# Restaging a hybrid decoder layer: decay rows, gated-delta query statistics and two sums moved between engines

## The chip, the cores and the metric

One Trainium2 chip, one core. The metric is the device time of one launch in microseconds (us), lower is better; the median of the runs counts. The core has a matrix engine (PE; PEld is its weight load), a vector engine (DVE), an activation engine (ACT), a general engine (POOL) and a queue engine for transfers (SP). Each engine goes through its own instructions in the order in which they were written and waits on semaphores for the others.

## What is computed

Two layers (DEPTH 2, D 1024) of a hybrid decoder for 256 prompt tokens and 8 sample tokens, in float32:

```
h = x + 0.5 * SwiGLU_1(RMSNorm(x))
p = RMSNorm(h) @ w_in      # attn q|k|v, delta q,k,v, z, beta, alpha, gates
A: sliding-window attention on q, k, v -> @ w_attn_o
B: gated DeltaNet: conv(4)+SiLU on delta q,k,v; l2norm of q and k;
   beta = sigmoid(.), g = -exp(A_log)*softplus(alpha + dt_bias)
   chunked delta rule, gated RMSNorm, -> @ w_dn_o
h = h + (sigmoid(gate_a)*A + sigmoid(gate_d)*B) @ w_out
y = h + 0.5 * SwiGLU_2(RMSNorm(h))
```

In the chunked delta rule of a chunk of 128 tokens and 4 heads, `decay = exp(G_i - G_j)` on and below the diagonal, `A = beta * (k k^T) * decay` below it, `(I + A)` is solved against the values and keys, and `qk = (q k^T) * decay` enters the output. The l2 norms of q and k need the sum of squares over the 128 elements of each head.

## The kernel before

A float32 product is made from high and low halves: `product` (L329 to L334) issues three matmuls for each 128x128 weight tile, high x high, high x low and low x high, over 264 columns (256 prompt and 8 sample tokens). Weights arrive in 1 MB units over SP's queue into a ring of three slots; ACT casts the high half (`split_head`, L308), DVE subtracts it for the low half (`split_tail`, L313).

A layer is a first FFN, the mix, and a second FFN. The mix begins with one small unit for beta and alpha (`pe_ba_product`, 8 weight tiles of 72 columns, so 24 matmuls) and then computes 38 tiles of `w_in` of 24 matmuls each (`pe_win`). Tile i needs the bank that DVE's evacuation of tile i-2 (`dve_evac`, L766) has freed. All other work of the mix hangs on these tiles: it is written into numbered slots, slot 2i in the middle of tile i and slot 2i+1 behind it, with one list for each engine (`pe_slot`, `dve_slot`, `act_slot`, `pool_slot`). That order is written by hand. On DVE each tile runs its slot 2i, the evacuation, half a weight split, the three remaining taps of a convolution (`dve_conv`, L870) and its slot 2i+1. On ACT it runs a whole weight cast at even i, slot 2i, the first tap (L877) and slot 2i+1.

The work the change touches, with its slots before:

- beta and alpha: the scale, three turns (slot 4), then `dve_ba`, `dve_ba_beta`, `dve_ba_decay` on DVE (slots 5 to 8) and Exp, Ln on ACT (slots 5 to 9). Statistics of the norm: `dve_factor` behind a weight split, `pe_spread` in the middle of tile 1, then a copy to `rs` that every evacuation multiplies by (L361).
- decay of chunk 0: `dve_decay_lhs` (slot 10, L1013) writes four pieces on DVE, `pe_decay` one 512-column product (slot 13, L1031), ACT takes Exp (L1036), DVE multiplies by the triangle (`dve_decay`, slot 14, L1040). Chunk 1 has the pieces from ACT (L1022), and the triangle in slot 28.
- keys: `pe_k_turn` (L1047) turns both chunks in slot 13 after the SiLU (L934, slot 11); ACT squares and sums them (L959); DVE `dve_stats` in slot 17, POOL's power, `dve_k_factor` in slot 18; `dve_A` (L1079) in slot 20 for chunk 0, 31 for chunk 1.
- the exchange through DRAM for the solve: ACT issues the store of A (`act_A_out`, L1100, slot 22, ahead of the square for the key's rope, `act_k_sq`, L1382), POOL loads the diagonal blocks, solves them (L1122, L1126) and stores the inverse (L1135), ACT loads it back (`act_T_in`, L1140, slot 36). Levels Y, Z, U (`pe_Y` L1153, `pe_Z` L1174) then combine the blocks from slot 39 on; DVE masks the Y result (`dve_Y`, L1161).
- delta queries: ACT squares the silu'd queries (L925), and PE sums them over the partitions with one-column products into a bank (`pe_stats`, L945, four of them ahead of each half of tile 15, two chunks); DVE `dve_stats` slot 31, POOL's power, `dve_q_factor` slot 33, then `dve_qk` (L1212) in slots 33 and 35.
- the output: `act_u0` (L1239, slot 57) and `act_u1` (slot 60) stand behind the softmax work of the same slot on ACT; `act_onorm` (L1312, slot 62) takes eight squares, each with its sum; `act_pv` (L1650) copies a softmax for PE.

The line that sets the tile order is

```
for i in range(W_IN_TILES):
    if i == 0:
        pe_win(L, 0, lambda: None)
    else:
        pe_win(L, i, lambda: (pe_spread(L, 1) if i == 1 else None, pe_slot(L, 2 * i)))
    pe_slot(L, 2 * i + 1)
```

Of the kernel before, what the change touches and what calls it, by code (L numbers as in the profile page):

```python
# [13 lines left out]
P = 128  # L14
# [203 lines left out]
def build(nc, stream, xT, params, consts, outs, ins, plan):  # L218

    ctx = ExitStack()  # L220
    with ctx:
# [80 lines left out]

        def split_head(L, u, r, use):

            nc.scalar.wait_ge(w_loaded[r], L * (16 * UNITS // RING) + (use * 16 + 16))
            nc.scalar.wait_ge(w_used.sem, w_used.at(L, u - 2))
            n = used_tiles(u) if isinstance(u, int) else UT
            nc.scalar.copy(slot(whi, r, 0, n), slot(raw, r, 0, n)).then_inc(w_head.sem, 1)  # L308
# [7 lines left out]
        def split_whole(L, u, r):  # L316

            n = used_tiles(u) if isinstance(u, int) else UT
            split_tail(L, u, r, 0, n).then_inc(w_tail.sem, 1)
# [314 lines left out]
        kdb, hbs, rq2, btk, kss = place("kdb", 8), place("hbs", 8), place("rq2", 8), place("btk", 8), place("kss", 8)  # L634
        dx, abc = place("dx", 64), place("abc", 64)
# [94 lines left out]
        def pe_win(L, i, mid):  # L730
# [55 lines left out]
        def dve_ba(L):  # L786
# [4 lines left out]
            VE.tensor_copy(bt[0:FULL, 16:24], BA_[0:FULL, 2 * FULL:2 * FULL + 8]).then_inc(v_ba.sem, v_ba.mark("bt2"))  # L791
# [125 lines left out]
        def act_conv_sq(L, g):  # L917
# [6 lines left out]
            if grp == "q":  # L924
                SE.activation(sq4, cv[:, cv_off(grp):cv_off(grp) + 4 * N], ACT.Square).then_inc(a_conv.sem, a_conv.mark("sq", grp))  # L925
# [12 lines left out]
        def pe_stats(L, n):  # L938

            c, h = n // 4, n % 4  # L940
            s3 = sq4.rearrange("p (h t) -> p h t", h=4)
            if n == 0:
                TE.wait_ge(a_conv.sem, a_conv.at(L, "sq", "q"))
                TE.wait_ge(v_at.sem, v_at.at(L, "kT"))
            TE.matmul(B7[:, 440 + n:441 + n], s3[:, h, tok(c)], one_col, start=True, stop=True)  # L945
            if n == 7:
                pe_stats_sample(L, "q")

        def pe_stats_sample(L, grp):
            o = {"k": 408, "q": 448}[grp]  # L950
            TE.wait_ge(a_conv.sem, a_conv.at(L, "sq sample", grp))
            TE.matmul(B7[0:FULL, o:o + 1], osq[:, :], one_col, start=True,
                      stop=True).then_inc(pe_dn.sem, pe_dn.mark("stats", grp))

        def act_k_stats(L):
            for c in range(2):
                SE.wait_ge(pe_dn.sem, pe_dn.at(L, "k tok", c))
                for h in range(H):
                    SE.activation(hs(M[0][("T", "U")[c]], h), hs(CB[c][0], h), ACT.Square,  # L959
                                  accum_out=kss[:, 4 * c + h:4 * c + h + 1]).then_inc(a_dn.sem, a_dn.mark("kss", c, h))  # L960

        def dve_stats(L, grp):
            o = {"k": 0, "q": 40}[grp]
            VE.wait_ge(pe_dn.sem, pe_dn.at(L, "stats", grp))
            if grp == "k":
                VE.wait_ge(a_dn.sem, a_dn.at(L, "kss", 1, 3))
            VE.tensor_scalar(st[:, o:o + 8], kss[:, :] if grp == "k" else B7[:, 440:448], 1.0, 4 * EPS, ALU.mult,
                             ALU.add).then_inc(v_dn.sem, v_dn.mark("ss", grp))
            VE.tensor_scalar(st[0:32, o + 8:o + 9], B7[0:32, 408 + o:409 + o], 1.0, 4 * EPS, ALU.mult,
# [41 lines left out]
        def dve_decay_lhs(L, c):  # L1011
            for h in range(H):
                VE.tensor_scalar(hs(M[c]["B"], h), con[:, K_LE:K_LE + P], g_[:, 4 * c + h:4 * c + h + 1], None,  # L1013
                                 ALU.mult).then_inc(v_dn.sem, v_dn.mark("tg", c, h))

        def act_decay_lhs(L, c):
            SE.wait_ge(a_conv.sem, a_conv.at(L, "stage", LAST_IN_CRAW))
            SE.wait_ge(g_mix.sem, g_mix.at(L, "conv", LAST_IN_CRAW))
            SE.wait_ge(v_conv.sem, v_conv.at(L, "tap3", 4 * LAST_IN_CRAW + 3))
# [5 lines left out]
        def pe_decay(L, c):  # L1025

            if c:
                TE.wait_ge(a_dn.sem, a_dn.at(L, "tg", c, 3))
            else:
                TE.wait_ge(v_dn.sem, v_dn.at(L, "tg", c, 3))  # L1030
            TE.matmul(CB[c][1][:, :], con[:, K_GT:K_GT + P], M[c]["B"][:, :], start=True,  # L1031
                      stop=True).then_inc(pe_dn.sem, pe_dn.mark("D", c))
# [5 lines left out]
        def dve_decay(L, c):  # L1038
            VE.wait_ge(a_dn.sem, a_dn.at(L, "E", c))
# [34 lines left out]
        def dve_A(L, c):  # L1074
            VE.wait_ge(pe_dn.sem, pe_dn.at(L, "kk", c))
            VE.wait_ge(v_dn.sem, v_dn.at(L, "E", c))
# [61 lines left out]
        def act_T_in(L, c):  # L1138
            SE.wait_ge(d_tout[c].sem, d_tout[c].at(L, 16))
            SE.dma_start(M[c]["TU"][:, :].rearrange("p (h d) -> p h d", h=H), matrices(t_dram, c, 2)).then_inc(d_tin[c].sem, 16)  # L1140
# [68 lines left out]
        def dve_qk(L, c):  # L1209
            VE.wait_ge(pe_dn.sem, pe_dn.at(L, "qk", c))  # L1210
            for h in range(H):
# [96 lines left out]
        def act_onorm(L, c):  # L1308

            SE.wait_ge(v_dn.sem, v_dn.at(L, "o", c))  # L1310
            for h in range(H):
                SE.activation(hs(M[0][("T", "Y")[c]], h), hs(M[c]["B"], h), ACT.Square,  # L1312
                              accum_out=oss[:, 4 * c + h:4 * c + h + 1]).then_inc(a_dn.sem, a_dn.mark("oss", c, h))
# [1346 lines left out]
```

## Time and profile before

| quantity | value |
|---|---|
| time, median of 3 runs | 1263.11 us (1262.42 to 1264.95) |
| time of the profiled execution | 1265.03 us |
| its span | 1263.2 us |
| mean granted clock of PE | 0.995 |
| PE busy | 1234.0 us, 98% |
| DVE busy | 896.8 us, 71% |
| ACT busy | 584.6 us, 46% |
| POOL busy | 109.7 us, 9% |

The span is what the profiler saw from the first to the last instruction; the time of the same execution lies 1.8 us above it. Starts of instructions are counted from the span's start. The second layer repeats the first 623.2 us later.

### The profile page before, as it was taken

To read this page: it belongs to the slowest core of one execution; us is meant where nothing else is said; L and a number is where in the kernel's file an instruction comes from. 1 tells how busy PE (TensorE), PEld (TensorE's weight loads), DVE (VectorE), ACT (ScalarE), POOL (GpSimd) and SP (SyncE) were. 2 spreads that over 40 slices of the span, in tenths; PEclk is the share of its full clock that TensorE was granted. 3 is DMA by queue.
4 is the path that set the end of the run, shared out by engine and by line. 5 is a ranking of instruction groups with operands and counts; after the bars stand their busy time and mean duration, and the time that the engine had idled before them with its cause. 6 is when DMAs were issued, how large, how long until landed. Compare 5 with 4: busy or idle time off the path is not lost.

```text
span 1263.2 us, 25531 instructions
## 1 busy us (share of the span) xinstructions
PE 1234.0 (98%) x10118; PEld 1219.9 (97%) x10118; DVE 896.8 (71%) x1587; ACT 584.6 (46%) x839; POOL 109.7 (9%) x201
## 2 busy tenths in 40 slices
PE   6999999999999999999999999999999999999999
PEld 6999999889999999999999999999899999999999
DVE  6777655868659877775567776568775798777755
ACT  5444443633446444443444444445444465444443
POOL 1000001066000000000000001001740000000000
PEclk9999999989999999999999999999999999999999
DMA  7455756444334555545545556555333345545555
GB/s 273 169 199 172 259 200 236 175 145 148 134 109 146 196 187 184 188 171 202 194 166 200 173 193 209 199 196 176 123 132 134 109 171 197 197 170 191 175 200 167
DMA packets 38883, 226.20 MB, mean 179 GB/s; under 512 B 4761, under 2 KB 10209, under 8 KB 13569
## 3 DMA queue, kind: packets, MB, share of 16 engines
q1 hardware_dynamic: 29088, 205.19, 46.6%
q10 hardware_dynamic: 8896, 16.37, 3.7%
q0 software_dynamic: 832, 3.72, 0.9%
q8 instruction: 45, 0.74, 0.2%
q14 instruction: 22, 0.17, 0.0%
HBM read 216.69 MB, written 10.85 MB: 180 GB/s over the span
## 4 chain that ended last, share of the span: by engine, by line
PE 81%; DVE 7%; ACT 5%; DMA 3%; POOL 3%; issue 2%; ACTq 0%; DVEq 0%; SPq 0%
PE bank L332 25%; PE bank L333 24%; PE bank L334 24%; DVE wlo L313 2%; ACT whi L308 2%; POOL dinv L1126 1%; POOL dtmp L1122 1%; DVE cv L870 1%; DMA a_dram<-m1B 1%; PE bank L1047 1%; PE bank L1153 1%; DMA dblk<-a_dram 1%; DMA a_dram<-m0B 1%; DMA x<-xT 1%; PE bank L1733 0%
## 5 line engine op out<-in xcount | busy, mean ns | idle before, releaser
L332 PE MATMUL bank<-xh,whi 128*128 128x264 f32 x2032 | 592.7, 292 | 11.8 <-DVE xl L2584 9.0
L333 PE MATMUL bank<-xl,whi 128*128 128x264 f32 x2032 | 578.0, 284 | 0.0
L334 PE MATMUL bank<-xh,wlo 128*128 128x264 f32 x2032 | 577.6, 284 | 0.0
L313 DVE TENSOR_TENSOR wlo<-raw,whi 128x2048 fp32r<-128x2048 f32 (+2 forms) x248 | 437.2, 1768 | 34.3 <-ACT whi L308 33.0
L332 PEld LDWEIGHTS bank<-xh,whi 128*128 128x128 f32 x2032 | 385.1, 190 | 14.4 <-DVE wlo L2577 8.9
L333 PEld LDWEIGHTS bank<-xl,whi 128*128 128x128 f32 x2032 | 385.2, 190 | 0.4
L334 PEld LDWEIGHTS bank<-xh,wlo 128*128 128x128 f32 x2032 | 383.2, 189 | 0.0
L308 ACT CAST whi<-raw 128x2048 fp32r<-128x2048 f32 (+1 forms) x191 | 354.9, 1859 | 26.6 <-PE bank L334 21.5
L332 PE MATMUL bank<-hh,whi 128*128 128x264 f32 x704 | 200.4, 285 | 0.0
L334 PE MATMUL bank<-hh,wlo 128*128 128x264 f32 x704 | 199.8, 284 | 0.0
L333 PE MATMUL bank<-hl,whi 128*128 128x264 f32 x704 | 199.3, 283 | 0.0
L334 PEld LDWEIGHTS bank<-hh,wlo 128*128 128x128 f32 x704 | 132.8, 189 | 0.0
L333 PEld LDWEIGHTS bank<-hl,whi 128*128 128x128 f32 x704 | 132.5, 188 | 0.0
L332 PEld LDWEIGHTS bank<-hh,whi 128*128 128x128 f32 x704 | 132.4, 188 | 0.0
L518 ACT CAST hh<-tbuf 128x264 f32 (+1 forms) x88 | 36.4, 413 | 203.0 <-DVE tbuf L458 203.0
L399 ACT ACTIVATE xh<-x,par 128x264 fp32r<-128x264 f32 x48 | 24.8, 517 | 154.7 <-DVE x L383 154.7
L456 DVE TENSOR_TENSOR gbuf<-tbuf,bank 128x264 f32<-128x264 f32 x88 | 37.7, 429 | 71.7 <-PE bank L334 68.8
L452 DVE SCALAR_TENSOR_TENSOR tbuf<-tbuf,gbuf 128x264 f32<-128x264 f32 x88 | 38.1, 433 | 47.1 <-ACT tbuf L516 47.1
L383 DVE SCALAR_TENSOR_TENSOR x<-bank,x 128x264 f32<-128x264 f32 x48 | 20.6, 430 | 67.5 <-PE bank L334 67.2
L516 ACT ACTIVATE tbuf<-gbuf 128x264 f32<-128x264 f32 x88 | 37.3, 424 | 63.5 <-DVE gbuf L481 63.5
L366 POOL TENSOR_TENSOR rst<-var,mhalf 88x3 f32<-88x3 f32 x6 | 7.3, 1209 | 461.5 <-DVE var L355 461.5
L388 DVE SCALAR_TENSOR_TENSOR xl<-x,par,xh 128x264 fp32r<-128x264 f32 x48 | 23.7, 494 | 28.1 <-ACT xh L399 28.1
(388 smaller groups left out, 1355.3 us busy)
## 6 DMA issues: line engine op xcount, KB each, us to landing
raw<-stream SPq DMA_DIRECT2D x193, 1024.0 KB, 4.8
states<-states ACTq DMA_DIRECT2D x4, 1024.0 KB, 5.0
out_dns<-states ACTq DMA_DIRECT2D x8, 512.0 KB, 3.0
raw<-stream SPq DMA_DIRECT2D x2, 512.0 KB, 6.6
t_dram<-pair POOLq DMA_DIRECT2D x2, 512.0 KB, 6.0
kc<-kct ACTq DMA_DIRECT2D x2, 512.0 KB, 6.2
vc<-vct ACTq DMA_DIRECT2D x2, 512.0 KB, 8.2
m0TU<-t_dram ACTq DMA_DIRECT2D x2, 512.0 KB, 3.7
```

Source lines behind the costliest of these rows:

```text
L308: nc.scalar.copy(slot(whi, r, 0, n), slot(raw, r, 0, n)).then_inc(w_head.sem, 1)
L313: return nc.vector.tensor_tensor(slot(wlo, r, lo, hi), slot(raw, r, lo, hi), slot(whi, r, lo, hi).bitcast(F32), ALU.subtract)
L332: nc.tensor.matmul(out, wh, mh, start=start, stop=False)
L333: nc.tensor.matmul(out, wh, ml, start=False, stop=False)
L334: return nc.tensor.matmul(out, wl, mh, start=False, stop=stop)
L383: nc.vector.scalar_tensor_tensor(out=tile_of(x, m), in0=bank[:, 0:N], scalar=scale, in1=tile_of(x, m), op0=ALU.mult, op1=ALU.add).then_inc ...
L388: nc.vector.scalar_tensor_tensor(out=tile_of(xl, m), in0=tile_of(x, m), scalar=par[:, col + m:col + m + 1], in1=tile_of(xh, m).bitcast(F32 ...
L399: nc.scalar.activation(tile_of(xh, m), tile_of(x, m), ACT.Copy, scale=par[:, col + m:col + m + 1]).then_inc(xh_done.sem, 1)
L452: nc.vector.scalar_tensor_tensor(out=t, in0=t, scalar=1.0, in1=g, op0=ALU.add, op1=ALU.mult).then_inc(glu_a.sem, 1)
L456: nc.vector.tensor_tensor(g, t, banks[2 * j + 1][:, 0:N], ALU.mult).then_inc(glu_free.sem, 1)
L516: nc.scalar.activation(tile_of(tbuf, j), tile_of(gbuf, j), ACT.Tanh, scale=0.5).then_inc(glu_t.sem, 1)
L518: nc.scalar.copy(hh_tile(f), tile_of(tbuf, j)).then_inc(glu_hh.sem, 1)
```

## The change

Six edits in the mix, in both layers:

1. Beta and alpha: ACT and DVE write the high and the low half of the 8 columns side by side into one 72-column operand, so each weight tile takes two matmuls in place of three, and `dve_ba` adds the halves after the turn. Their weight split touches 72 and 8 columns.
2. `dve_factor` stands ahead of the weight split, `pe_spread` behind tile 0; the taps of convolution tile 3 move from behind tile 3 to behind tile 4 on DVE.
3. Decay: both chunks' pieces come from ACT, the product is four of 128 columns, chunk 0 moves to slot 14 on PE; the key turn moves from slot 13 to 15, and what hangs on it one or two slots later on ACT, DVE and POOL (statistics 17 to 18, factor 18 to 19, `dve_A` of chunk 0 20 to 21). The triangle is left out of the factor for A and applied ahead of the query products (slots 24 and 32).
4. Delta queries: no squares over the partitions and no one-column products. PE turns both chunks (slot 33, 8 transposes), ACT squares each chunk whole (slot 34), DVE sums over the elements (`tensor_reduce`, slot 36), POOL's power moves to slot 42 and `dve_q_factor` to slot 45.
5. ACT's `act_u0`, `act_S1`, `act_u1` and the first `act_onorm` stand ahead of the softmax work of their slot; the first `act_onorm` moves from slot 62 to slot 60.
6. `act_onorm` takes one whole square for each chunk, and DVE sums it (`dve_onorm_sum`, slots 61 and 63).

```diff
@@ beta and alpha
-                mm = product(banks[7][:, 0:N], U_BA % RING, k, tile_of(xh, k), tile_of(xl, k), k == 0, k == KT - 1)
+                both = slot(whi, U_BA % RING, k, k + 1)[:, 0:BA_COLS]
+                TE.matmul(banks[7][0:BA_COLS, 0:N], both, tile_of(xh, k), start=k == 0, stop=False)
+                mm = TE.matmul(banks[7][0:BA_COLS, 0:N], both, tile_of(xl, k), start=False, stop=k == KT - 1)
@@ queries
-                    if i == 15:
-                        pe_stats(L, n)
...
-                SE.activation(sq4, cv[:, cv_off(grp):cv_off(grp) + 4 * N], ACT.Square).then_inc(a_conv.sem, a_conv.mark("sq", grp))
...
+        def act_q_squares(L, c):
+            SE.wait_ge(pe_dn.sem, pe_dn.at(L, "q tok", c))
+            SE.activation(q_squares(c), CB[1][c][:, :], ACT.Square).then_inc(a_dn.sem, a_dn.mark("q squares", c))
+
+        def dve_q_squares(L, c):
+            VE.wait_ge(a_dn.sem, a_dn.at(L, "q squares", c))
+            VE.tensor_reduce(qss[:, 4 * c:4 * c + 4], hd4(q_squares(c)), AX.X, ALU.add).then_inc(v_dn.sem, v_dn.mark("q sum", c))
+
+        def pe_q_turn(L, c):
+            if c:
+                TE.wait_ge(v_dn.sem, v_dn.at(L, "A", 1, 3))
+            else:
+                TE.wait_ge(a_dn.sem, a_dn.at(L, "K", 1))
+            pe_turn(L, c, lambda h: cvt("q", h)[:, tok(c)], CB[1][c], "q tok", (v_conv, ("silu", 1)))
@@ decay
-            TE.matmul(CB[c][1][:, :], con[:, K_GT:K_GT + P], M[c]["B"][:, :], start=True,
-                      stop=True).then_inc(pe_dn.sem, pe_dn.mark("D", c))
+            TE.wait_ge(a_dn.sem, a_dn.at(L, "tg", c, 3))
+            for h in range(H):
+                mm = TE.matmul(hs(CB[c][1], h), con[:, K_GT:K_GT + P], hs(M[c]["B"], h), start=True, stop=True)
+            mm.then_inc(pe_dn.sem, pe_dn.mark("D", c))
...
         def dve_decay(L, c):
-            VE.wait_ge(a_dn.sem, a_dn.at(L, "E", c))
+            VE.wait_ge(v_dn.sem, v_dn.at(L, "A", c, 3))
@@ output norm
-            for h in range(H):
-                SE.activation(hs(M[0][("T", "Y")[c]], h), hs(M[c]["B"], h), ACT.Square,
-                              accum_out=oss[:, 4 * c + h:4 * c + h + 1]).then_inc(a_dn.sem, a_dn.mark("oss", c, h))
+            SE.activation(M[0]["T"] if c == 0 else hd4(M[0]["Y"][:, :]), hd4(M[c]["B"][:, :]),
+                          ACT.Square).then_inc(a_dn.sem, a_dn.mark("osq", c))
+
+        def dve_onorm_sum(L, c):
+            VE.wait_ge(a_dn.sem, a_dn.at(L, "osq", c))
+            VE.tensor_reduce(oss[:, 4 * c:4 * c + 4], M[0]["T"] if c == 0 else hd4(M[0]["Y"][:, :]), AX.X,
+                             ALU.add).then_inc(v_dn.sem, v_dn.mark("oss", c))
@@ slots of PE
-            if s == 13:
+            if s == 14:
                 pe_decay(L, 0)
+            if s == 15:
                 pe_k_turn(L, 0)
                 pe_k_turn(L, 1)
...
+            if s == 33:
+                pe_q_turn(L, 0)
+                pe_q_turn(L, 1)
@@ slots of DVE
-            if s == 20:
+            if s == 21:
                 dve_A(L, 0)
@@ tiles on DVE
-                if i < 4:
+                if i < 3:
                     dve_conv(L, i)
+                elif i == 4:
+                    dve_conv(L, 3)
```

## Rows read from the trace of the kernel before

**Rows 1.** The page, part 1: busy time, share of the span, instructions.
```profile
PE 1234.0 (98%) x10118; PEld 1219.9 (97%) x10118; DVE 896.8 (71%) x1587; ACT 584.6 (46%) x839; POOL 109.7 (9%) x201
```

**Rows 2.** Whom PE waited for: line, releaser; us in total, times, longest.
```profile
PE bank L945 <- ACT gt L925: 3.2, 2, 1.6
PE bank L1047 <- DVE cv L934: 3.0, 2, 1.5
PE bank L1244 <- ACT m0K L1239: 2.4, 2, 1.2
...
PE bank L332 <- DVE craw L766: 1.1, 2, 0.5
...
PE bank L1656 <- ACT smx L1650: 0.8, 2, 0.4
```

**Rows 3.** PE in order of time: start, duration, instruction, idle time before it.
```profile
208.12 0.28 PE L332 MATMUL bank<-xh,whi 128*128 128x264 f32 x1
...
211.03 0.56 PE L349 MATMUL bank<-con,acc 128*88 128x1 f32 x6
...
236.57 1.09 PE L1047 MATMUL bank<-con,cv 128*128 128x128 f32 x8 [1.52 <-DVE cv L934]
237.42 0.36 PE L332 MATMUL bank<-xh,whi 128*128 128x264 f32 x1
```

**Rows 4.** DVE in order of time around tile 11.
```profile
250.59 1.12 DVE L1079 SCALAR_TENSOR_TENSOR m0B<-bank,btk,m0P 128x128 f32<-128x128 f32 x4
251.62 0.42 DVE L766 TENSOR_TENSOR z<-bank,rs 128x264 f32<-128x264 f32 x1
251.96 1.21 DVE L313 TENSOR_TENSOR wlo<-raw,whi 128x1024 fp32r<-128x1024 f32 x1
253.09 1.52 DVE L870 SCALAR_TENSOR_TENSOR cv<-craw,par,cv 128x256 f32<-128x256 f32 x3
```

**Rows 5.** ACT in order of time in the same stretch; ACTq issues DMAs.
```profile
251.74 0.40 ACTq L1100 DMA_DIRECT2D a_dram<-m0B  x1
252.18 0.43 ACT L1382 ACTIVATE gt<-ak 128x264 f32<-128x264 f32 x1 [0.43 <-DVE z L766]
```

**Rows 6.** PE in order of time after tile 11.
```profile
253.97 0.61 PE L1386 MATMUL bank<-ak,con 128*128 128x264 f32 x2
```

**Rows 7.** PE in order of time around tile 15.
```profile
267.43 1.45 PE L945 MATMUL bank<-con,gt 128*128 128x1 f32 x8 [1.62 <-ACT gt L925]
...
271.52 1.91 PE L1206 MATMUL bank<-cv 128*128 128x128 f32 x8
...
277.31 0.28 PE L332 MATMUL bank<-xh,whi 128*128 128x264 f32 x1
```

**Rows 8.** Stretches: length, busy per engine (instructions), granted clock, DMA share, GB/s.
```profile
237.00:242.00 5.00, 5.00 (x46) 5.00 (x43) 4.39 (x7) 3.37 (x19) 0.00 (x0) 1.00 0.49 197
267.00:275.00 8.00, 7.57 (x39) 7.60 (x39) 3.17 (x6) 1.20 (x4) 6.51 (x20) 0.57 0.06 22
892.00:896.00 4.00, 4.00 (x23) 4.00 (x23) 1.35 (x3) 0.00 (x0) 3.22 (x11) 0.57 0.00 0
```

**Rows 9.** DVE in order of time, tiles 15 to 20.
```profile
277.51 0.43 DVE L766 TENSOR_TENSOR crawv<-bank,rs 128x264 f32<-128x264 f32 x1 [7.27 <-PE bank L334]
...
294.13 0.41 DVE L1161 TENSOR_TENSOR m0Y<-bank,con 128x256 f32<-128x256 f32 x1
```

**Rows 10.** Two lines' instructions: duration in ns, least/median/most.
```profile
L1629 DVE TENSOR_REDUCE mx<-smx x32: 274/342/409, 330.3 to 1003.4; 128x1 f32<-128x128 f32 x16, 128x1 f32<-128x256 f32 x16
...
L1040 DVE TENSOR_TENSOR m1P<-m1P,con x2: 691/692/692, 266.2 to 889.4; 128x512 f32<-128x512 f32 x2
```

**Rows 11.** POOL's hand-over of the first solve, in order of time.
```profile
276.77 0.82 POOL L1135 DMA_DIRECT2D t_dram<-dinv  x1 [0.63 <-POOL dinv L1129]
```

**Rows 12.** The page, part 6: KB each, us from issue to landing.
```profile
m0TU<-t_dram ACTq DMA_DIRECT2D x2, 512.0 KB, 3.7
```

**Rows 13.** ACT in order of time: the third activation of the convolution.
```profile
306.57 1.08 ACT L914 ACTIVATE gt<-cv 128x1056 f32<-128x1056 f32 x1 [6.38 <-POOL cv L905]
```

More of the change, by code:

```diff
@@ L300, in build, with ba_cols @@
         y_out = ctx.enter_context(nc.semaphore("y_out"))
+        BA_COLS = 72
+        def ba_cols(t, r, lo, hi):
+            return slot(t, r, 0, KT).rearrange("p (k m) -> p k m", k=KT)[:, :, lo:hi]
         def split_head(L, u, r, use):
@@ L306, in split_head @@
             nc.scalar.wait_ge(w_used.sem, w_used.at(L, u - 2))
+            if isinstance(u, int) and u % UNITS == U_BA:
+                nc.scalar.copy(ba_cols(whi, r, 0, BA_COLS), ba_cols(raw, r, 0, BA_COLS)).then_inc(w_head.sem, 1)
+                return
             n = used_tiles(u) if isinstance(u, int) else UT
@@ L316, in split_whole @@
         def split_whole(L, u, r):
+            if isinstance(u, int) and u % UNITS == U_BA:
+                nc.vector.wait_ge(w_head.sem, w_head.at(L, u + 1))
+                nc.vector.tensor_tensor(ba_cols(whi, r, 8, 16), ba_cols(raw, r, 0, 8), ba_cols(whi, r, 0, 8).bitcast(F32),
+                                        ALU.subtract).then_inc(w_tail.sem, 1)
+                return
             n = used_tiles(u) if isinstance(u, int) else UT
@@ L634, in build @@
         kdb, hbs, rq2, btk, kss = place("kdb", 8), place("hbs", 8), place("rq2", 8), place("btk", 8), place("kss", 8)
+        qss = place("qss", 8)
         dx, abc = place("dx", 64), place("abc", 64)
@@ L951, in pe_stats_sample, with act_k_stats @@
             TE.wait_ge(a_conv.sem, a_conv.at(L, "sq sample", grp))
+            if grp == "q":
+                TE.wait_ge(v_at.sem, v_at.at(L, "kT"))
             TE.matmul(B7[0:FULL, o:o + 1], osq[:, :], one_col, start=True,
                       stop=True).then_inc(pe_dn.sem, pe_dn.mark("stats", grp))
-        def act_k_stats(L):
-            for c in range(2):
-                SE.wait_ge(pe_dn.sem, pe_dn.at(L, "k tok", c))
-                for h in range(H):
-                    SE.activation(hs(M[0][("T", "U")[c]], h), hs(CB[c][0], h), ACT.Square,
-                                  accum_out=kss[:, 4 * c + h:4 * c + h + 1]).then_inc(a_dn.sem, a_dn.mark("kss", c, h))
+        def act_k_stats(L, c):
+            SE.wait_ge(pe_dn.sem, pe_dn.at(L, "k tok", c))
+            for h in range(H):
+                SE.activation(hs(M[0][("T", "U")[c]], h), hs(CB[c][0], h), ACT.Square,
+                              accum_out=kss[:, 4 * c + h:4 * c + h + 1]).then_inc(a_dn.sem, a_dn.mark("kss", c, h))
@@ L1008, in dve_sample_kq @@
                                     op1=ALU.mult).then_inc(v_dn.sem, v_dn.mark("sample", grp))
[L1011 to L1014, printed above, removed]
         def act_decay_lhs(L, c):
-            SE.wait_ge(a_conv.sem, a_conv.at(L, "stage", LAST_IN_CRAW))
-            SE.wait_ge(g_mix.sem, g_mix.at(L, "conv", LAST_IN_CRAW))
-            SE.wait_ge(v_conv.sem, v_conv.at(L, "tap3", 4 * LAST_IN_CRAW + 3))
+            if c:
+                SE.wait_ge(a_conv.sem, a_conv.at(L, "stage", LAST_IN_CRAW))
+                SE.wait_ge(g_mix.sem, g_mix.at(L, "conv", LAST_IN_CRAW))
+                SE.wait_ge(v_conv.sem, v_conv.at(L, "tap3", 4 * LAST_IN_CRAW + 3))
             SE.wait_ge(v_ba.sem, v_ba.at(L, "g"))
@@ L1025, in pe_decay @@
         def pe_decay(L, c):
[L1027 to L1030, printed above, removed]
-            TE.matmul(CB[c][1][:, :], con[:, K_GT:K_GT + P], M[c]["B"][:, :], start=True,
-                      stop=True).then_inc(pe_dn.sem, pe_dn.mark("D", c))
+            TE.wait_ge(a_dn.sem, a_dn.at(L, "tg", c, 3))
+            for h in range(H):
+                mm = TE.matmul(hs(CB[c][1], h), con[:, K_GT:K_GT + P], hs(M[c]["B"], h), start=True, stop=True)
+            mm.then_inc(pe_dn.sem, pe_dn.mark("D", c))
         def act_decay(L, c):
@@ L1139, in act_T_in @@
             SE.wait_ge(d_tout[c].sem, d_tout[c].at(L, 16))
+            if c:
+                SE.wait_ge(v_dn.sem, v_dn.at(L, "q sum", 1))
             SE.dma_start(M[c]["TU"][:, :].rearrange("p (h d) -> p h d", h=H), matrices(t_dram, c, 2)).then_inc(d_tin[c].sem, 16)
@@ L2181, in act_slot @@
                 act_conv_sq(L, 0)
+            if s == 14:
                 act_decay(L, 0)
-                act_k_stats(L)
-            if s == 19:
+            if s == 15:
+                act_k_stats(L, 0)
+            if s == 16:
+                act_k_stats(L, 1)
+            if s == 20:
                 act_decays(L)
@@ L2203, in act_slot @@
                 act_conv_out(L)
+            if s == 57:
+                act_u0(L)
+            if s == 58:
+                act_S1(L)
+            if s == 60:
+                act_u1(L)
+                act_onorm(L, 0)
+            if s == 62:
+                act_onorm(L, 1)
             for p in range(4):
@@ L2217, in act_slot @@
                 act_states_in(L, 0)
-            if s == 57:
-                act_u0(L)
-            if s == 58:
-                act_S1(L)
-            if s == 60:
-                act_u1(L)
             if s == 61:
                 act_states_in(L, 1)
-            if s == 62:
-                act_onorm(L, 0)
-                act_onorm(L, 1)
             if s == 66:
```

84 lines of the change are left out of this document (50 added, 34 removed).

## The prediction

> **What bounds the kernel now.** I read the busy table first: PE is busy for 1234 us of a span of 1263 [rows 1]. A faster DVE or ACT is therefore worth nothing unless PE waits for it, and PE can only win by having fewer instructions, fewer waits or a higher clock. So the next view was the list of whom PE waits for [rows 2]. Each row there with a count of 2 is one wait per layer, and those the change touches come to 1.6 + 1.5 + 1.2 + 0.5 + 0.4 = 5.2 us a layer. The third view was the granted clock by stretches [rows 8]. PE runs at 2.4 GHz nearly everywhere, but behind the wait for the query squares and the one-column products that follow it [rows 7] the mean falls to 0.57 over 8 us in the first layer and over 4 us in the second; most of that is at the lower level, 1.2 GHz. Lost time is the stretch times one minus the mean: 8 x 0.43 = 3.4 us and 4 x 0.43 = 1.7 us. Last I read the engines in order of time, to see what is late next once a wait goes. A saving on PE at any tile moves everything behind it, up to the next place where another engine ends the wait.
>
> **Up to tile 8: beta and alpha, key turn.** The 24 matmuls for beta and alpha run from 208.12 to 211.03, 0.121 us each [rows 3]. Eight fewer are worth 0.97; because these products also follow the activations' low halves piece by piece, which bounds the gain below by 0, I take 0.8. The earlier copy of the norm factor and the taps moved behind tile 4 remove the evacuation wait of 0.5 [rows 2]; the two small additions on DVE in slot 5 are bounded by 0 and 0.4 and lie under the next product. The key turn moves from behind tile 6 to behind tile 7, so its wait of 1.52 for the SiLU goes [rows 3], with some 0.4 of gaps around the large decay product. In exchange tile 7 meets DVE, which now carries the taps of convolution tile 3 late (1.52, [rows 4]) in front of the evacuation of tile 5. A cost between 0 and the 1.5 that it replaces; I take 0.7, because ACT's cast also stands in that chain. The four decay products instead of one are worth 0 to 0.2; I take 0.1. Sum at tile 8: -0.8 - 0.5 - 1.9 + 0.7 - 0.1 = -2.6. The second chunk's decay adds -0.1 at tile 15.
>
> **Tile 11: a new wait.** `dve_A` of chunk 0 moves from ahead of tile 10's evacuation to behind it. It is 1.12 [rows 4] and now stands behind the evacuation (0.34 to the next start), the half split (1.13) and three taps (1.44). ACT's store of A waits for it, and queued on ACT behind the store (0.40) is the square for the key's rope (0.43) [rows 5]. PE needs that square about 0.5 after it reaches the rope product behind tile 11 [rows 6]. Counted from the start of tile 11: 0.2 until the evacuation starts + 0.34 + 1.13 + 1.44 + 1.12 = 4.2, with store and square and about 0.1 of hand-over 5.2. PE is there after 24 x 0.121 = 2.9, plus 0.5 = 3.4. So PE waits 1.8 where it waits for nothing now. What stands behind that on ACT, a first tap and a cast, has slack. Gain left at tile 12: 2.6 - 1.8 = 0.8; the bounds are 0 and 2.6 for the wait's cost. At tile 15: 0.9.
>
> **Tile 15: the query statistics.** The tile starts, by its wait, at 267.43 - 1.62 = 265.81 and the next tile at 277.31 [rows 7], 11.5 us. Without the wait, without the sixteen records of one-column products and at the full clock it is 24 x 0.121 = 2.9 and the two groups of eight key and query products. At the lower level the first took 1.91, so both take some 1.7 at the full clock. With 0.1 of switching that is 4.7: a gain of 6.8. In the second layer the clock costs 1.7 less [rows 8], so 5.1. At tile 16 the gain is then 7.7 and 6.0.
>
> **Added behind it.** PE gets eight transposes in slot 33: as the key's turn, 0.85 from start to start [rows 3]. DVE gets two sums over 512 elements. The rows have sums over 128 elements in 0.274 and over 256 in 0.409 [rows 10], 1.05 ns for each further element, so 0.68 each. It also gets the triangle of chunk 1, 0.69 [rows 10], and loses 0.3 with the query factor. That would be hidden, were DVE not busy without a gap from the evacuation of tile 15 at 277.51 to the end of the Y mask at 294.54, 17.0 us [rows 9]. With 1.4 + 0.7 - 0.3 it is 18.8. Tile 16 starts at 269.6 after the change and that evacuation 0.2 later, so the mask ends at 288.6, 5.9 earlier. PE's part until there is shorter by only the transposes, so DVE, not PE, sets the Z product. In the second layer its evacuation moves by 6.0, less 1.8: 4.2. The ends are 0 (no DVE work added on the path) and the full 1.8. I take 5.9 and 4.2.
>
> **POOL.** The third SiLU's activation waits for POOL until 306.57 [rows 13], since POOL has the second solve ahead of it, and that solve moves less than PE does: bounds 0 and 0.8. I take 0.4 lost in the first layer, 0 in the second.
>
> **The output.** With `act_u0` ahead of the exponentials the 1.2 wait of the state product goes [rows 2]; with the eight squares off ACT the 0.4 wait for the softmax copy goes. `act_u1` and the first whole square now stand ahead of another softmax copy of slot 61. By the 0.43 of 264 columns [rows 5] each is at most 0.86, so the new wait lies between 0 and 1.0; I take 0.4. The two sums on DVE (0.68 each) lie where it has gaps around the scores; without that cover they cost 1.4 a layer.
>
> **Sum.** First layer: -5.9 + 0.4 - 1.2 - 0.4 + 0.4 = -6.7. Second: -4.2 - 1.2 - 0.4 + 0.4 = -5.4. Together -12.1. The profiled execution took 1265.0 (span 1263.2, 1.8 around it), 1.9 above the median of 1263.11; from it the sum gives 1252.9, from the median 1251.0. The changed kernel is measured by a median, so I take 1251.5, near the latter. About 2.5 us, 0.2%, is what a measurement here can tell from no change.
>
> **Rivals.**
>
> *The clock falls behind the new wait at tile 11.* Against it: the key turn in the trace has a wait of 1.52 followed by eight transposes [rows 3], and the 5 us after it stayed at 1.00 [rows 8]. For it: the new wait is followed by two-column products, and the fall that the trace does show came after a wait of the same size and thin products. Price: 1.7 to 3.4 a layer, as [rows 8], part of it handed back where DVE sets the pace. Time 1253 to 1258.
> The Trainium skill ("TensorE: Matmul & The Clock Gate", Part 4) says that transposes do not count as activity for the clock like matmuls. This would speak against moving the key turn and adding a query turn; the stretch behind the key turn shows no fall here.
>
> *The wait at tile 11 does not arise*, because DVE has the taps done earlier than I count. Then 1.8 a layer stay: 1247.9.
>
> *The returned solve holds PE.* POOL hands over the first solve at 276.77 [rows 11]; this depends on A, which does not get earlier. Landing in DRAM and the load back of 3.7 [rows 12] follow. At present PE's Y product comes late enough; some 6 us earlier it may not. For it: 276.77 + 0.8 + two landings of about 3.7 is 285, and Y stands near 285 after the change. Against it: DVE is late there too, so only the excess counts. Price 0 to 2 a layer: up to 1255.5.
>
> *No net change.* Wait and DVE work give back all: this needs 12 us of new waits, against some 10 us if each upper bound above holds in full (tile 7 1.6, tile 11 1.6, POOL 1.2, output 1.2, the solve 4).
>
> *Slower.* The clock stays at the lower level from the wait at tile 11 on, fed by the query's transposes. Each us at 1.2 GHz costs 0.5. To be slower by 2.5 the two layers must lose 14.6 us more, that is 15 us at the lower level in each, tile 12 to past tile 16. The longest stretch in the trace was 7 to 8 us, and it ended by itself under product tiles [rows 8]. At 20 us in each it would be 1271.
>
> **Chances.** Forecast as it stands, with its bounds, 0.50; clock falls 0.17; no wait at tile 11 0.12; the solve holds PE 0.10; no net change 0.05; slower 0.06. Faster by over 0.2% in the first four: 0.89; within 0.2%: 0.05; slower: 0.06. The range reaches from the case with no wait at tile 11 and DVE's 1.8 hidden in both layers (1251.5 - 3.6 - 3.6 = 1244.3, of which I take 1245) to the end of the clock's case, 1258.
>
> **What the changed profile would show.** PE's list no longer has the query squares, the SiLU ahead of the key turn, or the state product, 2 lines of 3 us and one of 2.4. A new row of about 2 x 1.8 stands at the key rope's statistics behind ACT's square; another of some 2 x 0.7 at an evacuation before tile 8. The clock is 1.00 from tile 12 to 17 in both layers. The Z product of slot 40 waits for DVE, which is without a gap from tile 15 on. A softmax copy shows 2 x 0.4. Wrong would be: no wait at tile 11 with a larger gain, a clock below 0.9 between tiles 11 and 17, or a wait of Y for the load of the solve.

## Result, and the profile after

The changed kernel takes 1256.17 us in the median of 19 runs (1252.99 to 1262.59), the kernel before 1262.53 of 19 (1259.5 to 1264.95). The ratio of the means is 0.9959 with a 95% interval of 0.9946 to 0.9971: faster by 0.4%, less than half of the 0.9% that was forecast (1251.5, a gain of 11.6 us). By the medians the gain is 6.4. The measured time lies in the stated range, the size of the gain was wrong.

The profiled execution took 1254.93 us (span 1253.1), 10.1 less than that of before. So the two profiles nearly show the forecast's 12.1, while the medians show 6.4. Part of the 10.1 isn't the change's. In the profiled execution of before the clock fell once more, in the first FFN, which the change doesn't touch (PE's wait there, then the stretch with the granted clock, the figure before the last two):

```profile
23.69 0.60 PE L349 MATMUL bank<-con,acc 128*88 128x1 f32 x6 [1.45 <-DVE acc L2598]
25.00:29.00 4.00, 4.00 (x24) 4.00 (x23) 2.00 (x1) 0.00 (x0) 4.00 (x3) 0.57 0.20 39
```

That cost 1.7 us. In the profile of the changed kernel the wait is 1.39 and the clock stays at 1.00; its mix begins 0.9 earlier (207.18 against 208.12).

What differs between executions of one kernel is the granted clock. Two figures for each execution take it apart: the loss to the clock, (1 - mean granted clock) x span, and the time at full clock, which is the rest. The clock is given to three digits, so one execution's loss is known to about 0.6 us.

| kernel | executions | loss to the clock, mean | time at full clock, mean | executions with a clock of 0.999 or more |
|---|---|---|---|---|
| before | 59 | 3.3 us | 1259.2 us | 21 |
| changed | 25 | 5.8 us | 1251.2 us | 2 |

(The 59 are those that ran beside the experiments below; the 25 are the 19 and six of the first experiment.) At full clock the change gains 8.0 us. The clock takes 2.5 of them back. The forecast had the clock give 5.1. The 59 ran in four groups, each on another chip, with mean losses of 2.5 to 4.0; so a difference of 1.5 in the loss between two groups says little.

Part 1 of the page of the changed kernel, as in [rows 1]:

```profile
PE 1226.5 (98%) x10110; PEld 1214.8 (97%) x10110; DVE 900.8 (72%) x1591; ACT 584.7 (47%) x821; POOL 112.6 (9%) x201
```

Whom PE waited for in it, the rows that answer to [rows 2]:

```profile
PE bank L1421 <- ACT gt L1414: 3.4, 2, 1.7
PE bank L345 <- DVE craw L778: 2.6, 2, 1.8
PE bank L1201 <- DVE m0Y L1188: 1.6, 4, 0.6
...
PE bank L1688 <- ACT smx L1682: 0.5, 2, 0.3
```

The waits for the query squares, for the SiLU ahead of the key turn and for `act_u0` are gone. New are the key rope's statistics (L1421) behind ACT's square, 1.7 in each layer, the evacuation at tile 7, and the Z product behind DVE's mask (L1201). The same in order of time, PE of both layers, start, duration and idle time:

```profile
232.65 0.39 PE L345 MATMUL bank<-xh,whi 128*128 128x264 f32 x1 [1.80 <-DVE craw L778]
...
254.88 0.74 PE L1421 MATMUL bank<-con,gt 128*128 128x2 f32 x6 [1.68 <-ACT gt L1414]
...
850.16 0.39 PE L345 MATMUL bank<-xh,whi 128*128 128x264 f32 x1 [0.85 <-DVE craw L778]
...
870.88 0.74 PE L1421 MATMUL bank<-con,gt 128*128 128x2 f32 x6 [1.75 <-ACT gt L1414]
```

And the granted clock (the figure before the last two) by stretches, to be held against [rows 8]:

```profile
234.00:238.00 4.00, 4.00 (x23) 4.00 (x22) 3.55 (x6) 2.32 (x3) 0.00 (x0) 0.57 0.73 260
238.00:254.00 16.00, 15.20 (x127) 14.79 (x125) 11.14 (x27) 7.25 (x22) 1.66 (x1) 1.00 0.39 133
262.00:270.00 8.00, 8.00 (x70) 7.87 (x70) 6.30 (x11) 5.84 (x12) 6.98 (x14) 1.00 0.38 133
872.00:876.00 4.00, 4.00 (x22) 4.00 (x21) 1.72 (x4) 1.25 (x3) 3.47 (x6) 0.57 0.77 267
```

At tile 15 (262 to 270), where the clock fell before, it is 1.00. It fell instead 1.5 us behind the wait of 1.80 at tile 7 in the first layer, and 1.5 us behind the wait of 1.75 at the key rope in the second: 4 us at 0.57 each, 1.7 us lost each. Behind the same two waits' counterparts, 1.68 in the first layer and 0.85 in the second, it did not.

DVE's stretch between the evacuation of tile 15 and the Y mask, as [rows 9], and the sums by line:

```profile
271.37 0.43 DVE L778 TENSOR_TENSOR crawv<-bank,rs 128x264 f32<-128x264 f32 x1 [1.81 <-PE bank L347]
...
290.06 0.41 DVE L1188 TENSOR_TENSOR m0Y<-bank,con 128x256 f32<-128x256 f32 x1
```

```profile
L979 DVE TENSOR_REDUCE qss<-m1TU 128x4 f32<-128x512 f32 x4 | 2.5, 676 | 0.0
...
L1344 DVE TENSOR_REDUCE oss<-m0Y 128x4 f32<-128x512 f32 x2 | 1.4, 680 | 0.0
```

From 271.37 to the end of the mask at 290.47 it is 19.1 us; the forecast had 18.8, with sums of 0.68 each.

### The profile page after: what moved, and what is told of

Same layout as the page of the kernel before. It is cut to its first block, busy times and chain, and to the rows that moved or that the text cites. A ratio compares the mean times of both kernels' runs of the same rounds, so it can differ in the third digit from the quotient of the medians.

```text
span 1253.1 us, 25509 instructions
## 1 busy us (share of the span) xinstructions
PE 1226.5 (98%) x10110; PEld 1214.8 (97%) x10110; DVE 900.8 (72%) x1591; ACT 584.7 (47%) x821; POOL 112.6 (9%) x201
## 4 chain that ended last, share of the span: by engine, by line
PE 82%; DVE 11%; ACT 3%; DMA 2%; issue 2%; POOL 1%; ACTq 0%; DVEq 0%; SPq 0%; POOLq 0%
PE bank L345 25%; PE bank L346 25%; PE bank L347 25%; DVE wlo L321 3%; DMA raw<-stream 2%; DVE cv L890 1%; ACT whi L316 1%; PE bank L1201 1%; PE bank L1180 1%; DMA x<-xT 0%; PE bank L1765 0%; PE bank L1072 0%; DVE states L1881 0%; DVE gt L778 0%; PE bank L1056 0%
```

## Experiments

Each is timed beside the kernel before on the same chip. Theory A: the clock falls where PE has stood idle ahead of thin products (transposes, pieces, one or two columns), so each new wait costs its length and a chance of a fall. Theory B: it falls somewhere anyway. Theory C came up on the way: the solve's way through DRAM is next in line at the first Y product. One table of what was measured stands at the end of the section.

**The changed kernel again**, no edit.

> The changed kernel as it is, beside the others on one chip. Its profiled execution had a granted clock of 0.997 and 1254.9 us, its median over 19 executions was 1256.2. Theory A (the clock falls where PE has stood idle 1.7 to 1.8 us ahead of thin products, at tile 7 or at the key's rope): median 1256, mean clock 0.995 to 0.997, and the stretches at half clock in the new profile lie again right behind one of these two waits. Theory B (the clock falls somewhere in each execution whatever PE waits for): the same time, but the half-clock stretches lie at other places.

Median 1257.35 in six runs, clock 0.992 to 0.999. The stretches where its clock fell:

```profile
255.00:259.00 4.00, 4.00 (x23) 3.97 (x22) 1.75 (x4) 0.36 (x3) 2.59 (x6) 0.58 0.61 240
937.00:945.00 8.00, 8.00 (x45) 7.23 (x43) 3.54 (x14) 0.99 (x4) 0.00 (x0) 0.57 0.47 145
```

The first stands 2 us behind the key rope's wait at 253.00, as A says. The second stands at the Y and Z products of the second layer, with no wait over 0.6 us near; it begins 2.8 us behind the start of sixteen products of eight columns. So A is not all of it: the places change from execution to execution, and the clock falls in thin stretches without a wait too.

**The square ahead of the store of A.**

```diff
+            if s == 22:
+                act_k_sq(L)
             for c in range(2):
                 if s == (22, 32)[c]:
                     act_A_out(L, c)
-            if s == 22:
-                act_k_sq(L)
```

> The square for the key's rope goes ahead of the store of A on ACT. The two waits of 1.7 us at the key rope's statistics go under both theories. Some of it comes back at the first Y product, because the load of the solved inverse is issued at 282.1 and lands 3.8 later, at 285.9, and Y stands at 286.6 now: of 1.7 earlier about 0.7 is left in each layer. Theory B: clock as in the changed kernel, so 1.4 us less than it (1254.8). Theory A: the half-clock stretches behind this wait go too, about one of 1.7 us per execution, so 1253 and a clock higher by 0.001 to 0.002.

Median 1258.80, a miss under both theories. At full clock it is 1249.6, 1.6 less than the changed kernel as expected, but the loss to the clock is 13.5 on average, and in five of twelve executions the clock is 0.980 to 0.982. The first Y product in its profile, and the stretch behind it:

```profile
287.74 1.97 PE L1180 MATMUL bank<-m0TU,m0B 128*128 128x64 f32 x8 [3.30 <-DMA m0TU<-t_dram]
```

```profile
287.00:304.00 17.00, 16.26 (x73) 16.05 (x74) 6.86 (x16) 3.10 (x5) 11.14 (x34) 0.50 0.24 73
379.00:393.00 14.00, 14.00 (x67) 13.11 (x67) 7.93 (x21) 4.69 (x11) 0.00 (x0) 0.51 0.23 77
```

In the first layer PE now reaches Y early and stands 3.3 us until the inverse is back from DRAM. The clock fell at 287.0, still inside the wait, and 17 us ran at 0.50. This is the rival "the returned solve holds PE", at 3.3 where the expectation's figures left 1.0. In the second layer Y was not held. That this wait brought the clock down in all five of the slowest executions is not shown, since one of them was profiled.

**A back in slot 20.**

```diff
-            if s == 21:
+            if s == 20:
                 dve_A(L, 0)
```

> The A product of chunk 0 goes back ahead of tile 10's evacuation on DVE (slot 20). The 1.7 us waits go, and the store of A and the solve start some 3 us earlier relative to the tiles, so that Y isn't held. Theory B: 3.4 us less than the changed kernel (1252.8) at the same clock. Theory A: 1251, with a clock higher by 0.001 to 0.002.

Median 1253.95 in six runs, ratio 0.994 (0.9919 to 0.9961). The key rope's wait is gone, but in the first layer Y is held again:

```profile
286.68 1.97 PE L1180 MATMUL bank<-m0TU,m0B 128*128 128x64 f32 x8 [3.30 <-DMA m0TU<-t_dram]
```

```profile
286.00:294.00 8.00, 7.32 (x37) 7.32 (x38) 1.95 (x5) 2.30 (x2) 6.20 (x20) 0.57 0.33 107
```

The store of A is 5 us earlier than in the changed kernel, yet POOL asks for its blocks only 2.3 earlier (255.82 against 258.16): the key rope's power and a convolution stand ahead of it on POOL. That is not what holds Y, though. The load of the inverse was issued 2.6 earlier than in the changed kernel, but it took 7.1 us to land in place of 3.8. Here are, for this kernel and then for the changed one, the load on ACT's queue, the next 1 MB weight unit on SP's queue, and the load's time to landing:

```profile
279.50 0.40 ACTq L1167 DMA_DIRECT2D m0TU<-t_dram  x1
279.64 0.33 SPq L2528 DMA_DIRECT2D raw<-stream  x1
DMA to landing us min/median/max: 7.1/7.1/7.1
...
282.10 0.37 ACTq L1167 DMA_DIRECT2D m0TU<-t_dram  x1
283.32 0.33 SPq L2528 DMA_DIRECT2D raw<-stream  x1
DMA to landing us min/median/max: 3.8/3.8/3.8
```

With a landing of 3.8 the inverse would have been there at 283.3, and PE reached Y at 283.4. All 28 layers of the 14 profiles agree: where a weight unit was issued within 0.3 us of the load, the load took 6.6 to 7.1 and Y was held (four layers: here, the first layer with the square first, and both layers of the query edit alone below); where the next unit came 0.5 us or more behind it, the load took 3.7 to 4.3 and Y was not held by it. No run moved the weight unit alone, so that it is the cause is read from these rows and not tested.

**POOL asks for the blocks two slots earlier.** With A in slot 20:

```diff
+            if s == 23:
+                pool_A_in(L, 0)
             if s == 24:
                 pool_k(L)
...
                 c = (25, 34).index(s)
-                pool_A_in(L, c)
+                if c:
+                    pool_A_in(L, c)
```

> As the kernel with A in slot 20, and POOL issues the load of the diagonal blocks two slots earlier, ahead of the key rope's power and the convolution of the sample columns, so that its landing (2.3 to 6.4) lies beside them and the solve ends some 2.5 earlier. Y then no longer waits for the load of the inverse (3.3 us in the first layer in the profile of the kernel with A in slot 20). Both theories: 1249 to 1250 at full clock. Theory A: no wait above 1 us but the one at tile 7, loss 3 us, median 1252. Theory B: loss 5 to 6, median 1255.

> The kernel with A in slot 20 and the blocks' load two slots earlier, a second time, for more executions of it: 1248.7 and a granted clock of 1.000 in all five so far. Theory A (idle waits ahead of thin products, above all those at the key rope and at Y, bring the falls): again 0.999 to 1.000 and 1248.5 to 1249.5. Theory B (falls come anywhere, the five were luck): a clock of 0.995 to 0.997 on average, 1252 to 1255.

First time 1248.73 in five runs, ratio 0.9892 (0.9875 to 0.991), all at a clock of 1.000. Second time 1250.76 in five, ratio 0.9911 (0.9897 to 0.9926), clocks 0.999, 0.999, 0.997, 0.997 and 0.986. No wait at Y and none at the key rope. The load of the inverse now goes out 1.2 us ahead of the weight unit and lands in 3.7, so the earlier blocks and the missed weight unit are not told apart here. The first result looked like A in full; the second shows what is left. Its profile is the execution at 0.986:

```profile
369.00:383.00 14.00, 14.00 (x68) 13.11 (x67) 7.70 (x20) 4.69 (x11) 0.00 (x0) 0.51 0.23 77
990.00:1005.00 15.00, 15.00 (x76) 14.11 (x76) 8.51 (x26) 4.69 (x11) 0.00 (x0) 0.54 0.21 70
233.00:237.00 4.00, 4.00 (x24) 4.00 (x23) 3.61 (x5) 2.87 (x7) 0.00 (x0) 0.59 0.47 162
939.00:943.00 4.00, 4.00 (x23) 3.93 (x22) 0.38 (x2) 0.00 (x0) 0.00 (x0) 0.57 0.75 240
```

One fall stands behind tile 7's wait (1.81) and one behind the products of eight columns, without a wait. The two long ones lie where PE alternates three full products with two-column products against the states, without a wait over 0.2 us ahead of them.

**Taps later.** The taps of convolution tile 3 behind tile 5.

```diff
-                elif i == 4:
+                elif i == 5:
                     dve_conv(L, 3)
```

> The taps of convolution tile 3 go behind tile 5 in place of tile 4, so that the evacuation of tile 5 no longer stands behind them. The waits of 1.80 and 0.85 us at tile 7 shrink to 0.2 or less under both theories, 2.4 us. The DVE chain up to the Z product keeps its length. Theory B: 2.4 us less than the changed kernel (1253.8), same clock. Theory A: no half-clock stretch at tile 7, so 1252.5.

Median 1260.08, a miss. Tile 7's wait shrank to 0.74 and 0, but the SiLU became late for the key turn (0.9), everything up to A with it, and the key rope's wait doubled in both layers:

```profile
255.31 1.06 PE L1421 MATMUL bank<-con,gt 128*128 128x2 f32 x6 [3.35 <-ACT gt L1414]
...
875.70 0.74 PE L1421 MATMUL bank<-con,gt 128*128 128x2 f32 x6 [3.35 <-ACT gt L1414]
```

```profile
255.00:263.00 8.00, 7.69 (x39) 7.66 (x40) 4.00 (x9) 2.67 (x5) 4.79 (x10) 0.57 0.52 170
876.00:881.00 5.00, 5.00 (x31) 5.00 (x31) 2.29 (x7) 2.06 (x4) 3.51 (x6) 0.66 0.75 254
```

Here the clock fell behind that wait in both layers, and none of the eleven executions was above 0.996. A wait twice as long, a fall in each layer: this speaks for A.

**Waits filled.** Products that nobody uses ahead of both waits, and ahead of the key rope's alone (the lower edit).

```diff
+            if i == 7:
+                for n in range(7):
+                    TE.matmul(CB[1][1][:, 0:N], tile_of(xh, 0)[:, 0:P], tile_of(xh, 1), start=True, stop=True)
             TE.wait_ge(win_free.sem, win_free.at(L, i - 1))
...
+            for n in range(13):
+                TE.matmul(CB[1][1][:, 0:N], tile_of(xh, 0)[:, 0:P], tile_of(xh, 1), start=True, stop=True)
             TE.wait_ge(a_at.sem, a_at.at(L, "k sq"))
```

> The changed kernel with idle time of PE filled: 7 product matmuls of 264 columns that nobody uses ahead of the wait at tile 7 (0.85 us) and 13 (1.57 us) ahead of the wait at the key rope's statistics. At full clock the time stays that of the changed kernel (1251.0 to 1251.2 worked out from time and granted clock of each execution). Theory A (the idle waits ahead of thin products bring the falls): the loss to the clock, 5.8 us on average in 25 executions, falls to 3 or 4, median 1254. Theory B (the falls come from the thin products themselves, anywhere): loss and median as before, 1256 to 1257.

> The changed kernel with only the wait at the key rope's statistics filled, by 13 product matmuls that nobody uses. Filling both places gave a loss to the clock of 4.0 us on average in six executions, against 5.8 without. Theory A with the key rope as the place: 4 us again, median 1255. If tile 7 is the place: 5.8 and 1256 to 1257.

Medians 1254.97 (six runs) and 1256.35 (twelve); full clock 1251.2 and 1251.5, so the filling costs nothing. The loss is 4.0 and 4.4, together 4.3 with a standard error of 0.9, against 5.8 with 0.5. That is the direction of A, and five of the eighteen executions are at 1.000 where none of the 25 of the changed kernel was, but the means are not apart by more than chance would allow. All five are of the second group, and beside that one the kernel before lost least, too (2.5). Clock of the kernel with both filled:

```profile
233.00:240.00 7.00, 6.56 (x56) 6.56 (x57) 6.53 (x11) 4.53 (x9) 0.00 (x0) 1.00 0.44 152
254.00:262.00 8.00, 7.84 (x67) 7.83 (x67) 6.72 (x16) 3.39 (x8) 5.14 (x11) 1.00 0.50 168
936.00:940.00 4.00, 4.00 (x23) 4.00 (x22) 0.85 (x3) 0.04 (x1) 0.00 (x0) 0.58 0.51 180
```

Behind both places it is 1.00; the fall at the Z products stays, and 1.7 more were lost at 25 us in the first FFN, behind a wait of 1.73.

**The query edit alone, on the kernel before**, with slots and functions as in the change (edit 4), the triangle and the rest as before.

> The kernel before with the query statistics of the change alone (turn, whole squares, sums on DVE). By the prediction's terms, at full clock: the waits of 1.6 a layer and some 2.1 of one-column products go, 0.85 of transposes and some DVE work at the Z product come: 4 to 5 less than before's 1259.0 at full clock, so 1254 to 1255. Theory A: no wait takes the place of the one removed, so the loss to the clock falls from 3.8 on average to 2 or less: median 1257. Theory B: the loss stays at 3.8 or more: median 1258 to 1259.

Median 1267.67 in seven runs, ratio 1.0045 (1.0029 to 1.006): the edit that carries the largest term of the forecast makes the kernel slower. The first Y product in both layers, and the clock behind it:

```profile
288.96 1.10 PE L1166 MATMUL bank<-m0TU,m0B 128*128 128x64 f32 x8 [2.46 <-DMA m0TU<-t_dram]
...
912.55 1.76 PE L1166 MATMUL bank<-m0TU,m0B 128*128 128x64 f32 x7 [2.61 <-DMA m0TU<-t_dram]
```

```profile
288.00:296.00 8.00, 7.04 (x46) 6.98 (x47) 3.53 (x9) 2.30 (x2) 6.41 (x20) 0.79 0.39 136
912.00:920.00 8.00, 7.45 (x37) 7.45 (x38) 1.93 (x5) 2.30 (x2) 6.41 (x20) 0.57 0.31 110
```

The load of the inverse is the wait again, 2.5 in each layer. It took 6.6 and 7.1 us to land, with a weight unit issued 0.1 ahead of it and 0.3 behind it.

**The same with a shorter first solve.**

```diff
-            for j in range(DB - 1):
+            steps = DB - 1 if c else 8
+            for j in range(steps):
...
-                name = ("sub", c, j) if j < DB - 2 else ("solved", c)
+                name = ("sub", c, j) if j < steps - 1 else ("solved", c)
```

> The kernel before with the query edit alone, and POOL's first solve cut from 15 steps to 8 (7 steps of elimination left out, so the inverse of chunk 0 is incomplete). The query edit alone gave 1267.7, with Y held 2.5 us in each layer by the load of the inverse. Theory C (this wait and the fall of the clock behind it are what turned the gain into a loss): no wait at Y, 1254 to 1255 at full clock, a loss to the clock of 2 to 4 us, median 1257. If the edit's own work (transposes, sums on DVE) is the cost: still 1263 or more.

Median 1254.82 in five runs, ratio 0.9953 (0.994 to 0.9966), all at 0.999 or 1.000. Y follows without a wait, and the clock there stays up:

```profile
285.02 1.00 PE L1167 MATMUL bank<-m0TU,m0B 128*128 128x64 f32 x8
```

```profile
282.00:290.00 8.00, 8.00 (x69) 7.90 (x67) 7.55 (x17) 2.90 (x4) 6.45 (x14) 1.00 0.48 170
905.00:913.00 8.00, 8.00 (x69) 7.93 (x69) 7.03 (x18) 3.10 (x5) 6.84 (x16) 1.00 0.44 154
```

PE's instructions are the same, POOL's first solve is shorter, and 12.8 us lie between the two medians: 4.4 at full clock, where the two waits make 5.1, and 8.4 of clock. C is shown in so far as the inverse's return is what turns the query edit's gain into a loss. Two things are not shown. The load now lands in 4.1 and 3.7, 1.2 us ahead of the weight unit; the shorter solve and the missed weight unit are again not told apart, and by the landing alone Y would not have been held. And not all of the clock belongs to this wait: in the profile of the query edit alone 5.1 us were lost at the two places shown, 1.7 at 25 us in the first FFN and 1.7 at 325 us behind the products of eight columns. So the falls at Y cost as much here as the waits, and more with the square first (8.5 for 3.3).

**Taps between evacuation and split.** The kernel with the early blocks, and at tile 5 the taps ahead of the weight split.

```diff
                 dve_evac(L, i, evac_target(i))
+                if i == 5:
+                    dve_conv(L, 3)
                 dve_levels(L, 2 * i + 1)
                 split_half(L, U_IN + i // 2 + AHEAD, i % 2)
...
-                elif i == 4:
-                    dve_conv(L, 3)
```

> The same kernel, and the taps of convolution tile 3 stand behind the evacuation of tile 5 but ahead of the weight split that follows it, so that the evacuation is 1.5 earlier and the SiLU no more than 0.4 later. The waits of 1.77 and 0.84 at tile 7 go. Both theories: 2.2 to 2.6 less at full clock, 1246.5, if Y still isn't held by the load of the inverse; if it is (theory C, the solve is next in line), 1247.5 to 1248.5 and, where that wait exceeds 1.5 us, falls of the clock again.

Median 1255.55, a miss. The waits at tile 7 shrank to 0.4 and 0, but others took their place, the largest at the turned rope of the key, and its one fall in the profile lies in the two-column stretch of the second layer:

```profile
255.81 0.55 PE L700 MATMUL bank<-con,kT 128*128 128x128 f32 x3 [1.15 <-DVE kT L1432]
```

```profile
984.00:998.00 14.00, 14.00 (x67) 13.11 (x67) 7.80 (x21) 4.69 (x11) 0.00 (x0) 0.51 0.22 75
```

At full clock it is 1249.7, 1.6 more than without this edit where 2.4 less was expected. How much of the 1.6 the small waits (0.4 and 1.15 in each layer) explain stays open.

**Early blocks and tile 7 filled**, 14 products, else as the kernel with the early blocks.

> The kernel with A in slot 20 and the early load of the blocks, and the last wait above 1 us, at tile 7 (1.8 in the first layer, 0.85 in the second), filled with 14 product matmuls that nobody uses (1.7 us, so the second layer loses 0.85). At full clock 1249 to 1250, against 1247 to 1249 without. Theory A: no fall behind tile 7; falls remain only in the stretches of two-column products late in the mix, where the profile of the kernel without the filling had 14 us in each layer: loss 0 to 4 us in most executions, median 1250 to 1252. If falls come anywhere: loss 5 to 6 on average, 1255.

Median 1248.99 in four runs, ratio 0.9888 (0.9869 to 0.9906), clock 0.999 once and 1.000 three times. This, with the kernel without the filling, is the fastest version. Whom PE waited for in it:

```profile
PE bank L345 <- DVE xl L2646: 8.8, 1, 8.8
PE bank L345 <- DVE wlo L321: 1.5, 1, 1.5
PE bank L345 <- DVE gt L781: 1.2, 2, 0.6
PE bank L1723 <- DVE otok L1713: 1.2, 2, 0.6
```

The first two are at the start of the kernel; in the mix no wait is above 0.62.

| kernel | executions | median | loss to the clock, mean | full clock, mean |
|---|---|---|---|---|
| before | 59 | 1262.5 | 3.3 | 1259.2 |
| changed | 25 | 1256.8 | 5.8 | 1251.2 |
| square first | 12 | 1258.8 | 13.5 | 1249.6 |
| A in slot 20 | 6 | 1254.0 | 4.8 | 1250.0 |
| A in slot 20, early blocks | 10 | 1249.9 | 2.8 | 1248.1 |
| the same, taps swapped | 6 | 1255.6 | 6.3 | 1249.7 |
| the same, tile 7 filled | 4 | 1249.0 | 0.3 | 1249.0 |
| taps later | 11 | 1260.1 | 6.8 | 1254.4 |
| both waits filled | 6 | 1255.0 | 4.0 | 1251.2 |
| rope filled | 12 | 1256.4 | 4.4 | 1251.5 |
| query edit alone | 7 | 1267.7 | 8.7 | 1259.4 |
| the same, short solve | 5 | 1254.8 | 0.3 | 1255.0 |

## Why the prediction was wrong

**The step that failed is the clock at tile 15.** The prediction read 3.4 and 1.7 us of lost clock from one profile [rows 8] and booked them as gained for good ("so 5.1" in the second layer, 6.8 in the first, hold them). Two things are wrong with that. The profiled execution of before was one in which much was lost: 5.1 at this place alone, where 59 executions lose 3.3 on average in all, so at most 3.3 could be won. And the fall moved instead of going: the changed kernel loses 5.8. The prediction's own sign of being wrong, a clock below 0.9 between tiles 11 and 17, is there: 0.57 at 872 to 876. Without the clock the sum was -7.0 (12.1 less 5.1), and at full clock -8.0 was measured.

At tile 15 itself the working held: the tile took 4.9 us (266.30 to 271.17) for 4.7 forecast, at a clock of 1.00. The gain lasted where no new wait took the place of the old one: the query edit with the shorter solve lost 0.3 to the clock, against 2.5 for the kernel before on the same chip. In the two profiles the changed kernel is 4.7 us shorter from the first mix to the second and 4.4 from there to the end, with a new fall of 1.7 in each part; without these falls it would be 6.4 and 6.1, where 6.7 and 5.4 were forecast.

**The new wait at the key rope held to a tenth**: 1.8 forecast, 1.68 and 1.75 found, by the row and the releaser named. What was missing is its second price. "The clock falls behind the new wait" stood among the rivals with 0.17 and 1253 to 1258; 1256.2 is in it, and the profiles show falls behind this wait in the second layer of the first execution, the first of the second, and in both where the wait was doubled. That the wait alone accounts for the 2.5 us is not shown: filling it left a difference that is within chance, and falls at the Z products and among the two-column products have no wait ahead of them. What raised the loss from 3.3 to 5.8 stays open in that part.

**Tile 7** was mis-sized in the first layer: 0.7 forecast, 1.80 found, 0.85 in the second. In the first layer ACT's cast waited 0.84 for the weights to land before the split and the taps could go.

**The Z product and the sums on DVE** came as said: sums of 0.68 each, 19.1 us for 18.8, DVE without a gap, waits of 0.57 and 0.27 at the first Z of the two layers. **The output**: the wait of 1.2 is gone. At the softmax copies the forecast had one wait of 0.4 go and another of 0.4 come; one of 0.27 is left. The 0.4 lost to **POOL** does not show as a wait of PE; the third SiLU's activation moved 6.5 earlier, to 300.08.

**The returned solve** did not hold PE in the changed kernel's profile: the load landed at 285.9, and the key rope's wait and DVE let PE reach Y only at 286.6. It was priced at 0 to 2 a layer, with landings of about 3.7. Where it held PE, for 2.5 to 3.3, the load itself took 6.6 to 7.1: that landing was mis-sized. The query edit alone shows 2.5 a layer plus the clock, in all 12.8 us against the kernel with the shorter solve.

**Transposes.** The Trainium skill ("TensorE: Matmul & The Clock Gate", Part 4) says that transposes do not count as activity for the clock as products do; it was weighed as speaking against the two turns. The fastest version has both turns in both layers, and its clock is 0.999 to 1.000; so these sixteen transposes a layer did not bring the clock down there.

## What to carry to other kernels

Before a fall of the clock is booked as a gain, look at its mean over many executions and ask whether it goes or moves; a forecast is better made at full clock, with the clock as a term of its own. When a wait of PE goes, look for the longest round trip that ends shortly behind it (here store, solve on POOL, load back): it is the next bound, and it can turn the edit into a loss. Look also at what its transfers meet: a load that went out together with a weight unit took 6.6 to 7.1 us here in place of about 3.8. A new wait of PE is priced twice, by its length and by the chance that the clock falls behind it.

## What the hardware showed that was not expected

One and the same kernel has different falls in each execution: the clock of the changed kernel ranged from 0.992 to 0.999 in 25, and the time with it from 1253.0 to 1262.6, while the time at full clock varied with a standard deviation of 1.1. A fall lasted about 4 or 8 us, or 14 to 17; the longest all stand where Y, Z or two-column products are strewn among the full ones, though others there ended after 4 or 8. In the second profile with early blocks two long ones alone cost 14 us (29 us at 0.51 and 0.54).

Three places, seen over all profiles, show how far theory A holds. At the one-column products of the first FFN (around 23.6 us), which no edit here touches, PE waited up to 1.92 us in the 14 profiles; the clock fell behind the waits of 1.45, 1.73 and 1.92 and behind none of the other eleven, up to 1.39. Yet at tile 7 of the first layer, of seven waits between 1.39 and 2.11, only those of 1.80 and 1.81 had a fall behind them. And in five profiles a fall begins 1.9 to 2.8 us behind the start of the sixteen products of eight columns, with no wait ahead of it.
